# Transposing tiles 8 to 15 of a normalised input by DMA transfers instead of TensorE and VectorE

**Profiler page.** One profiled execution on the slowest core, in us unless ns is written; L12 is line 12 of the kernel. 1 busy time (PEld: TensorE's weight loads), 2 busy tenths in 40 slices (PEclk: granted clock), 3 DMA queues, 4 the chain that ended last, 5 costly groups with the idle time before them and its releaser, 6 DMA issues.

```text
span 889.6 us, 18046 instructions; the slowest of 8 cores (881.1 to 889.6 us)
## 1 busy us (share of the span) xinstructions
PE 778.8 (88%) x6216; PEld 421.6 (47%) x6216; DVE 448.1 (50%) x721; ACT 517.2 (58%) x621; POOL 244.4 (27%) x343
## 2 busy tenths in 40 slices
PE   2779999999899899999999997988899999995763
PEld 1334444575555455555454554544455455542321
DVE  2445444332337554556478474354544554453676
ACT  3324427886656677576455567856676777763031
POOL 2446542321000332310334523030404040402220
PEclk9999999999999999999999999999899999998887
DMA  8662345431610200220001355112211122122222
GB/s 211 150 143 87 91 108 121 108 82 25 104 41 1 48 2 1 96 49 1 1 1 24 61 84 128 29 24 60 96 49 25 60 63 94 25 60 60 95 40 103
DMA packets 46839, 58.97 MB, mean 66 GB/s; under 512 B 35488, under 2 KB 35616, under 8 KB 45472
## 3 DMA queue, kind: packets, MB, share of 16 engines
q1 hardware_dynamic: 43728, 43.14, 16.9%
q0 software_dynamic: 2880, 14.16, 9.5%
q10 hardware_dynamic: 144, 0.52, 0.2%
HBM read 55.19 MB, written 8.39 MB: 71 GB/s over the span
## 4 chain that ended last, share of the span: by engine, by line
PE 65%; DVE 12%; issue 8%; DMA 5%; POOL 5%; ACT 4%; DVEq 0%; SPq 0%; ACTq 0%; POOLq 0%
PE psR L822 20%; PE psA L958 14%; PE psS L929 9%; PE psS L822 6%; PE psR L1016 4%; PE psR L827 3%; DMA ZONE<-x 3%; ACT ZONE L1402 2%; DMA ZONE<-w_in 1%; DVE HT L1323 1%; DVE ZONE L1181 1%; PE psR L1026 1%; DVE HT L1317 1%; PE psS L925 1%; DVE ZONE L1048 1%
## 5 line engine op out<-in xcount | busy, mean ns | idle before, releaser
L1402 ACT ACTIVATE ZONE<-psS,bias 128x1024 bf16<-128x1024 f32 (+3 forms) x340 | 326.9, 1007 | 132.1 <-PE psS L929 111.2
L958 PE MATMUL psA<-VA,ZONE 128*128 128x129 bf16 x3034 | 221.6, 223 | 10.6 <-DVE ZONE L1192 4.5
L958 PEld LDWEIGHTS psA<-VA,ZONE 128*128 128x128 bf16 x3034 | 193.2, 99 | 69.3 <-issue 25.9
L929 PE MATMUL psS<-QT,KT 64*128 64x512 bf16 (+3 forms) x858 | 135.0, 363 | 9.6 <-ACT ZONE L1402 7.4
L822 PE MATMUL psR<-HT,WB 128*128 128x512 bf16 x536 | 127.5, 381 | 3.7 <-DVE SGA L1220 2.8
L822 PEld LDWEIGHTS psR<-HT,WB 128*128 128x128 bf16 x536 | 47.4, 98 | 73.3 <-issue 25.6
L1402 ACT ACTIVATE ZONE<-psS,bias_own 128x1024 bf16<-128x1024 f32 (+3 forms) x69 | 65.5, 999 | 21.6 <-PE psS L929 15.6
L1550 POOL TENSOR_SCALAR v<-ss 128x1 f32<-128x1 f32 x32 | 7.2, 224 | 210.5 <-DVE QT L1299 80.5
L929 PEld LDWEIGHTS psS<-QT,KT 64*128 64x128 bf16 x858 | 33.7, 94 | 61.8 <-issue 40.3
L1493 POOL TENSOR_SCALAR c<-rs,neglam 128x4 f32<-128x4 f32 x16 | 7.0, 437 | 194.3 <-DVE rs L1209 194.3
L1016 PE MATMUL psR<-HT 128*128 128x512 bf16 x192 | 49.5, 384 | 4.4 <-DVE HT L1317 3.8
(11 more groups left out here) (187 smaller groups left out, 1011.8 us busy)
## 6 DMA issues: line engine op xcount, KB each, us to landing
ZONE<-x SPq DMA_DIRECT2D x32, 512.0 KB, 4.5
y<-HT SPq DMA_DIRECT2D x16, 512.0 KB, 2.6
WB<-w_in POOLq DMA_DIRECT2D x6, 1024.0 KB, 10.1
KT<-x SPq DMA_DIRECT2D x8, 512.0 KB, 3.6
VA<-x SPq DMA_DIRECT2D x8, 512.0 KB, 3.7
HT<-w_g POOLq DMA_DIRECT2D x1, 2048.0 KB, 15.4
ZONE<-w_in POOLq DMA_DIRECT2D x1, 1024.0 KB, 13.1
MIXC<-w_in POOLq DMA_DIRECT2D x1, 1024.0 KB, 15.8
```

The source lines that it names most:

```text
L929: ins = pe.matmul(m.psS[b][:, j * 512 + s0 * 128:j * 512 + s1 * 128], lhsT=m.KT[64 * j:64 * j + 64, h, kt * 128:(kt + 1) * 128], rhs=m.QT[ ...
L958: ins = pe.matmul(m.psA[bk][:, col * 129:col * 129 + 129], lhsT=m.ET[e][:, j * 512 + sb * 128:j * 512 + (sb + 1) * 128], rhs=m.VA[:, t["h" ...
L1402: act.activation(out=dst.rearrange("p (j q) -> p j q", j=2)[:, :, s0:s1], in_=scores, func=AF.Exp, bias=bias, scale=1.0).then_inc(sem["exp ...
```

**Old kernel.**

- time, median of 3 runs: 889.1 us (888.49 to 890.58)
- profiled execution, its own time: 890.6 us
- its span, slowest core (core 0): 889.6 us
- spans of the 8 cores: 881.1 to 889.6 us
- PE busy: 778.8 us (88%)
- VectorE (DVE) busy: 448.1 us (50%)
- ScalarE (ACT) busy: 517.2 us (58%)
- GpSimd (POOL) busy: 244.4 us (27%)
- chain that ended last: PE 65%, DVE 12%, issue 8%, DMA 5%, POOL 5%, ACT 4%

**Reference program.**

```python
h = rmsnorm(x, mix_norm_g)
z = h @ w_in            # q | k | v | gate_attn | B | C | h_conv | gate_conv, 512 columns each
lam = exp(sum(lq1 * lk1)) - exp(sum(lq2 * lk2)) + lambda_init
o_attn = (softmax(q1 k1^T / 8 - slope |t - s|) - lam * softmax(q2 k2^T / 8 - slope |t - s|)) v   # 4 heads
o_attn = rmsnorm(o_attn, subln_g) * (1 - lambda_init) * silu(gate_attn)
o_conv = B * conv3(C * h_conv) * silu(gate_conv)
x = x + concat(o_attn, o_conv) @ w_out
x = x + sigmoid(rmsnorm(x, ple_norm_g) @ w_ple_gate) * (p @ w_ple_proj)
y = rmsnorm(x, final_norm_g)
```

**Change tried.** Tiles 8 to 15 are no longer transposed by TensorE and copied by VectorE: a transposing transfer, issued by SyncE in the place of the two steps in the plan, writes XN to HT. Its landing is counted by two new semaphores, one for each half of XN; the projections of V, K and Q that read those tiles, and the normalisations that overwrite XN, wait for it. The banks that the first 8 tiles' transposes used are handed to attention after tiles 6 and 7.

```diff
+OWN_PE = 8
@@ plan_projections
     def turned(k):
-        p.add("x_p", k)
-        p.add("ht", k)
+        if k < OWN_PE:
+            p.add("x_p", k)
+            p.add("ht", k)
+        else:
+            p.add("x_d", k)
         if k + 6 < 20:
             p.add("load_x", k + 6)
         if k >= 2 and k + 2 < 16:
@@ Landings
+        self.xo = some("landed_xo", 2)
+    def turned_first(self, k):
+        return self.xo[k % 2], 16 * ((k - OWN_PE) // 2 + 1)
@@ tensor_program, "v"
-            if k < 16:
+            if k < OWN_PE:
                 pe.wait_ge(*done("ht", k))
+            elif k < 16:
+                pe.wait_ge(*ld.turned_first(k))
             else:
                 pe.wait_ge(*ld.turned(k))
@@ tensor_program, "kq"
-            if h == 0 and j < 4:
+            if h == 0 and 4 * j < OWN_PE:
                 pe.wait_ge(*done("ht", 4 * j + 3))
+            elif h == 0 and j < 4:
+                pe.wait_ge(*ld.turned_first(4 * j + 2))
+                pe.wait_ge(*ld.turned_first(4 * j + 3))
@@ tensor_program, "pv"
-                            pe.wait_ge(*done("ht", 14 + bk))
+                            pe.wait_ge(*done("ht", OWN_PE - 2 + bk))
@@ vector_program, "xn"
+            elif k >= OWN_PE + 2:
+                dve.wait_ge(*ld.turned_first(k - 2))
             elif k >= 2:
                 dve.wait_ge(*done("x_p", k - 2))
@@ sync_program
+        elif kind == "x_d":
+            k = key
+            sp.wait_ge(*done("xn", k))
+            sp.dma_start_transpose(out=m.HT[:, :, k * 128:(k + 1) * 128], in_=m.XN[k % 2]).then_inc(ld.xo[k % 2], 16)
```

**Predicted.** TensorE was taken as the bound; against at most 3.7 us saved stood late transfers, shifting the last block of K by -3 to +11 us. Taking +4 us gave 893 us, range 886.5 to 900 us.

**After the run.** Change in run time: +0.83%.

| | before | after |
|---|---|---|
| time, median | 888.8 us | 896.98 us |
| ratio after / before | | 1.0083, 95% interval 1.0057 to 1.011 |
| span, slowest core | 889.6 us (core 0) | 896.5 us (core 1) |
| PE busy | 778.8 us | 777.8 us |
| VectorE (DVE) busy | 448.1 us | 442.7 us |

The kernel is slower by 0.83%, 7.4 us by the ratio. One of the four runs behind the median of 896.98 us was a slow one, at 973.09 us; the fast ones took 895.02 to 897.58 us, and every ratio here is taken from fast runs alone. The slowest core is another one in the two profiles, and the cores reach the stretch of the change at different moments, so the cores are compared over one stretch: from the first projection of Q (whose weights land late) to the first scores of the attention, read from TensorE's timeline of each core.

What follows compares the result with a forecast made beforehand.

Steps and rivals of the forecast that it cites:

- The saving on TensorE: Between about 71 and 118 us, removing the eight transposes of tiles 8 to 15 saves at most 3.7 us.
- At most: Upper limit put on TensorE's gain from eight removed transposes: 7 x 0.45 + 0.55 = 3.7 us.
- VectorE's eight copies: Copies for tiles 8 to 15 on VectorE: they go too, but lie off the chain; no saving was counted.
- The loop: Tiles 8 to 15: landing, normalisation, load issue and semaphores follow in turn, 5.2 to 7.4 us a tile against TensorE's 3.9.
- The last transfer: Transfer 15: lands 1.2 us after transfer 14 leaves at 100 to 111 us, so at 104 to 118 us.
- The point at which TensorE would be stopped: The last block of K, begun at 107.06 us before, needs transfer 15 and moves by -3 to +11 us.
- the prediction's own turns: Transfer 9 leaves near 74 us; each tile then takes 5.2 to 7.4 us, five turns to transfer 14.
- ScalarE, stopped in order behind late loads: VectorE and ScalarE, held behind late normalisations and loads, keep PSUM banks longer, which forbids the shift's low end, -3 us.
- the PSUM banks named: PSUM banks held longer by VectorE and ScalarE, stopped in order; no separate size given.
- The size, +4 us: Shift taken for the last block of K, from -3 to +11 us, handed on to the attention behind it.
- The other side: Landings of 3.2 us throughout and no stop in order keep nearly the whole saving: 886 us; faster was given 0.18.

**Why the prediction was right in its direction and short in its size.**

The main cause: from the second on, the eight transfers run one after the other, 6.3 us a tile, because the normalisation of tile k+2 waits for transfer k to land (XN has two halves) and transfer k+1 stands in SyncE's order behind a load that waits for that normalisation. TensorE needs a tile about every 4 us there. Taking away either wait alone, by a load one turn later in the order (882.69 us, 0.9935 of the kernel before) or by four buffers instead of two (884.34 us, 0.9941), turns the loss of 0.83% into a gain. With both waits in place the changed kernel took 896.98 us.

Point by point:

- The saving on TensorE, 3.7 us from eight transposes of 0.45 to 0.55 us on the chain, held: with no transpose of these tiles in any form the kernel was 3.1 to 7.1 us faster than before. "At most" was put wrongly: of the eight on the chain three took 0.55 us and five 0.45 us, 3.9 us. The Trainium skill, "TensorE: Matmul & The Clock Gate", section "Part 4: PE-mode transpose", gives about 275 ns as the duration of one 128x128 transpose inside a kernel; 64 of them one after the other would be 17.6 us, an estimate from that page. The trace has a mean duration of 220 ns for one of the 64, but they overlap: eight in a row advance the chain by 0.45 us, 56 ns each, and from this advance the 3.7 us are added up.
- That VectorE's eight copies of 0.69 us lie off the path held: had they counted too, the kernel with no transpose of these tiles would have come out near 880 us; it took 885.28 us.
- The loop was named before the run as landing, normalisation, issue of a load and next transfer, 5.2 to 7.4 us a tile. Measured: 4.4 + 1.3 + 0.33 us and 0.3 us of semaphores, 6.3 us. It is inside, and it was the right mechanism. (The 0.2 us put down for semaphores stood in none of the rows named for it.) The last transfer was forecast to land at 104 to 118 us; it left at 108.7 us and landed at 112.7 us. The prediction's "lands 1.2 us after" the transfer before it can only mean that it leaves then.
- The point at which TensorE would be stopped failed. The prediction let it run on until the last block of K, which needs tile 15. In the trace that block starts without a wait, because TensorE had been stopped before: 4.40 us for the transfer of tile 11, then 2.11 us for sums of squares of K; another 0.94 us for those of Q came right behind the block. By the prediction's own turns the transfer of tile 11 lands between 87.6 and 94.2 us, and V of tile 11 began at about 90 us in the kernel before (core 0); the loop had only to be held against every tile's first use and not the last one's.
- That ScalarE, stopped in order behind late loads, would cost something held, but by another way than the PSUM banks named: ScalarE copied K and Q late, so GpSimd squared them late, and TensorE waited for the squares. On one of the eight cores only, core 5, TensorE also waited for VectorE's copy of V, 1.50 us.
- The size, +4 us against 7.4 us by the ratio, was short, and that it came as near is in part luck: the +4 us stood for a wait at the last block of K that never came, and earlier stops took its place. On core 1 that block began 6.0 us later in the stretch that starts with the first projection of Q, and another 1.6 us came behind it.
- A term was left out of the sum: TensorE's clock. Behind the stop of 4.40 us the granted clock was 0.50, 1.2 GHz, and eight matmuls took 3.57 us in place of 1.89 us, the next sixteen 4.30 us in place of 3.62 us: 2.4 us together. From the first projection of Q to the first scores core 1 went from 66.17 to 73.82 us, 7.65 us more. TensorE's idle time there rose from 0.56 to 8.64 us, which is 8.1 us; the first sixteen matmuls of Q took 5.83 us against 5.30 us, 0.5 us; with 2.4 us of clock and 3.7 us saved, 7.3 us are accounted for, and 0.4 us are not taken apart. The stage behind the stretch gave nothing back: from the first scores to the end core 1 took 756.0 us before and 756.6 us after. The Trainium skill, same page, section "What's actually happening", says that the array's clock is gated to a half or to full by how busy the engine has been; the trace agrees, with 0.50 behind the idle stretch and 1.00 later.
- The other side, named as 886 us if the transfers kept ahead of the projections, is what came about once either wait was taken away. The condition was put wrongly, though: landings of 3.2 us were held to be needed. With the load moved by one turn the landings took 5.1 us in the median, longer than in the changed kernel, and the time was 882.69 us.

Not settled: which of the two ways to take a wait away is the better (the intervals of 0.9935 and 0.9941 overlap), and how much of the longer landing, 4.4 us against 3.2 us, comes from the load just ahead of the transfer.

**What to carry to other kernels.**

When work moves from an engine to a transfer, write down the cycle that the new waits close, through the buffer that is reused and through the order of the queue that issues, and compare one turn of it with the time in which the consumer takes a tile, at every tile and not only at the last; the busy times said nothing of it here (TensorE 778.8 us before, 777.8 us after). A landing of 4.4 to 5.1 us in place of a step of 0.45 us on the chain did no harm here once two tiles could be under way, so break the cycle first, by order or by a further buffer, before the transfer is judged. A stop on TensorE is to be priced with the slower matmuls behind it, here 2.4 us behind 4.40 us, not by its length alone.

**What was not expected of the hardware.**

The transfer of tile 8, sent at 53.6 us while the weights of Q were on their way, took 13.2 us from issue to landing (12.2 and 13.9 us in the two kernels with one of the two waits taken away), against 4.0 to 4.5 us for the seven others of the changed kernel. No harm to the weights shows: over the eight cores their own landing took 10.8 to 13.1 us before and 10.6 to 12.9 us after.

The transposing transfers hold small packets: those under 512 B went from 35488 to 43936, 1056 more for each tile of 256 KB, and the kernels with one of the two waits taken away, which keep all of them, still gained as much as the one with no transpose at all.
